# Keys chosen head by head beside alternating query and expert tiles, in a two-layer transformer with product-key experts

## What was changed

In `route` the queries' tiles and expert tiles alternate: each half slab holds two query tiles, the next two expert tiles, and four turns of the loop do 16 of each. VectorE ranks a head's two lists and chooses for this head in all four token blocks; the one-hot comparison and the product with the keys' numbers are done in bf16 pairs. The softmax of all heads, the experts' numbers and the gates follow once (`chosen`). Of the other 16 expert tiles the first layer does 12 ahead of the choices' transposes and 4 behind them; the second does 8 ahead of them and 8 in quarters, one quarter with each of the 32 spread groups. In the first layer no modulation slab is computed ahead of the spread and twelve are inside it. The slabs in memory are laid out in the new order.

```diff
-ADA_AHEAD, ADA_ROUND = 4, 2
+ADA_AHEAD, ADA_ROUND = 0, 3
...
+LATE = (CK - 4, CK - 2 * ROUNDS)
...
+        cand = part(ring, NRING, TB * NCAND).rearrange("p (b n) -> p b n", b=TB)
+        cand2 = part(ring, NRING + 448, TB * NCAND).rearrange("p (b n) -> p b n", b=TB)
+
+        twice = part(ring, NRING + 896, TB * K * 2).bitcast(BF16).rearrange("p (l k u) -> p l k u", k=K, u=2)
+        onehot = part(ring, NRING + 1024, 1024).bitcast(BF16).rearrange("p (l n) -> p l n", l=2 * TB)
+        picked = part(ring, NRING + 2048, 1024).bitcast(BF16).rearrange("p (l n) -> p l n", l=2 * TB)
...
-                with pe.Fori(0, N_WQ // PAIR) as it:
+
+                with pe.Fori(0, PH // 2) as it:
                     pair = it + first // PAIR
 
                     def key_scores(g):
 
-                        pe.wait_ge(mm_free, pair * 8 + (g + 1 + 4))
-
-                        pe.wait_ge(key_free, it * 8 + (layer * HP + g + 1))
-                        bank = tps if g % 4 < 2 else obk
+                        pe.wait_ge(mm_free, pair * 8 + (4 * (g // 2) + g % 2 + 1 + 4))
+
+                        pe.wait_ge(key_free, it * 4 + (layer * HP + g + 1))
+                        bank = tps if g < 2 else obk
                         for tb in range(TB):
-                            s = pe.matmul(bank[:, g % 2, tb * P:(tb + 1) * P], qT[:, g % 4, tb * P:(tb + 1) * P],
+                            s = pe.matmul(bank[:, g % 2, tb * P:(tb + 1) * P], qT[:, g, tb * P:(tb + 1) * P],
                                           sub_keys(it, g), start=True, stop=True)
                         s.then_inc(key_done, 1)
 
-                    for g in range(8):
-                        if g % 2 == 0:
-                            half_landed(g // 2, pair)
-                        bank_free(pair * 8 + g)
-                        transposed_tile(g // 4, g % 4, hT)
-                        if g:
-                            key_scores(g - 1)
-                    key_scores(7)
+                    for a in range(2):
+                        half_landed(2 * a, pair)
+                        for j in range(2):
+                            bank_free(pair * 8 + (4 * a + j))
+                            transposed_tile(a, j, hT)
+                        half_landed(2 * a + 1, pair)
+                        for j in range(2):
+                            key_scores(2 * a + j)
+                            bank_free(pair * 8 + (4 * a + 2 + j))
+                            expert_tile(a, 2 + j)
+
+            def expert_tile(k, j, of=range(DC)):
+
+                for c in of:
+                    at = j * D + c * P
+                    m = pe.matmul(proj[:, j, 0:DT], wring[:, k, at:at + P], hT[:, c, GB * P:T],
+                                  start=(c == 0), stop=(c == DC - 1))
+                if c == DC - 1:
+                    m.then_inc(mm_done, 1)
+
+            def more_tiles(first, a, b):
+
+
+                for t in range(a, b):
+                    n = 4 * first + 2 * HP + t - HP
+                    if t % 2 == 0:
+                        half_landed(n // 2 % 4, n // 8)
+                    bank_free(n)
+                    expert_tile(n // 4 % 2, n % 4)
...
-            def first_dots(layer, first):
-
-
...
-            def experts(layer, first, job):
+            def choices(layer, job):
 
                 pe.wait_ge(key_free, layer * HP + HP + 4)
                 pe.wait_ge(choice_set, layer + 1)
                 for b in range(TB - GB):
-                    transposes(job + b, [choice[:, b, c, :] for c in range(3)])
+                    transposes(job + b, [choice[:, GB + b, c, :] for c in range(3)])
+
+            def experts(layer, first, job):
+
                 pe.wait_ge(tr_free, job + 2)
...
-                            modulation(ADA_AHEAD + r * ADA_ROUND + g // 4, g % 4)
+                            for n in range(4 * ADA_ROUND * g // RGROUPS, 4 * ADA_ROUND * (g + 1) // RGROUPS):
+                                modulation(ADA_AHEAD + r * ADA_ROUND + n // 4, n % 4)
                 else:
-                    with pe.Fori(0, ROUNDS) as it:
-                        for g in range(RGROUPS):
-                            spread_group(it * RGROUPS + (layer * CHUNKS * SGROUPS + g), g % 2)
+                    for g in range(SGROUPS):
+
+                        t, quarter = LATE[1] + g // 4, g % 4
+                        n = 4 * S_WQ2 + HP + t
+                        if quarter == 0:
+                            if t % 2 == 0:
+                                half_landed(n // 2 % 4, n // 8)
+                            bank_free(n)
+                        expert_tile(n // 4 % 2, n % 4, range(2 * quarter, 2 * quarter + 2))
+                        spread_group(g + CHUNKS * SGROUPS, g % 2)
...
+                all_read(first)
...
             route(0, S_WQ1)
-            first_dots(0, S_Z1)
+            more_tiles(S_WQ1, HP, LATE[0])
+            choices(0, TR_T1)
+            more_tiles(S_WQ1, LATE[0], CK)
             pe.wait_ge(c_silu, 1)
             pe.wait_ge(in_bias, 16)
-            pe.wait_ge(z_act, CK + 4)
-            for n in range(ADA_AHEAD):
-                for quarter in range(4):
-                    modulation(n, quarter)
+            all_read(S_ADA)
             experts(0, S_EXP1, TR_T1)
...
-            first_dots(1, S_Z2)
+            more_tiles(S_WQ2, HP, LATE[1])
+            choices(1, TR_T2)
             experts(1, S_EXP2, TR_T2)
...
+            def route(layer, first, func):
+
+                with act.Fori(0, PH // 2) as it:
+                    for j in range(8):
+                        act.wait_ge(mm_done, it * 8 + (4 * first + j + 1))
+                        g, t = 2 * (j // 4) + j % 4, 2 * (j // 4) + j % 4 - 2
+                        if j % 4 < 2:
+                            act.wait_ge(key_done, it * 4 + (layer * HP + g + 1))
+                            act.activation(qT[:, g, :], proj[:, j % 4, :], ACT.Copy).then_inc(mm_free, 1)
+                        else:
+                            act.activation(first_z[:, bass.ds(it * 4 + t, 1), :].rearrange("p i t -> p (i t)"),
+                                           proj[:, j % 4, 0:DT], func).then_inc(mm_free, 1)
...
+                more_gelus(first, HP, LATE[layer] - 2, func)
+                gates(layer)
+                more_gelus(first, LATE[layer] - 2, LATE[layer], func)
...
+                        if layer and g % 4 == 0 and (g or not opening):
+                            t = LATE[1] + 2 * it + g // 4 - 1
+                            more_gelus(first, t, t + 1, func)
...
+            def choose(h):
+
+
+                s = tops[:, :, 2 * h:2 * h + 2, :]
...
-            def key_numbers(tb, m):
-
-                ids = topi[:, tb, :, :].rearrange("p (h c) k -> p h c k", c=2)
-                op, arg = ((ALU.logical_shift_right, 4), (ALU.bitwise_and, 15))[m]
-                link(v.tensor_single_scalar(half_u, posu, arg, op))
-                link(v.tensor_copy(half_f, half_u))
-                link(v.tensor_tensor(onehot, bcast(half_f, 3, grid), iota2[:, 0:K, 0].unsqueeze(1).unsqueeze(1).to_broadcast(grid),
-                                     ALU.is_equal))
-                link(v.tensor_tensor(onehot, onehot, bcast(ids[:, :, m, :], 2, grid), ALU.mult))
-                link(v.tensor_reduce(idf[:, m, :, :] if tb < GB else by_head(choice[:, tb - GB, m, :]), onehot, AX, ALU.add))
-
-            def by_head(t):
-                return t.rearrange("p (h k) -> p h k", h=PH)
...
+                link(v.scalar_tensor_tensor(posu, pos_row, 0.0, pos_f, ALU.max, ALU.add))
+
+                v.tensor_single_scalar(half_u[:, :, 0, :], posu, 4, ALU.logical_shift_right)
+                link(v.tensor_single_scalar(half_u[:, :, 1, :], posu, 15, ALU.bitwise_and))
+                v.tensor_copy(twice.rearrange("p (b c) k u -> p b (c k) u", c=2),
+                              bcast(topu[:, :, 2 * h:2 * h + 2, :].rearrange("p b c k -> p b (c k)"), 3, [P, TB, 2 * K, 2]))
+                link(v.tensor_copy(half_b, half_u.rearrange("p b c k -> p (b c k)")))
+                pairs = [P, TB * K, K, 2]
+                link(v.tensor_tensor(onehot.rearrange("p l (q j u) -> p (l q) j u", j=K, u=2),
+                                     bcast(in_pairs(half_b), 2, pairs), bcast(iota2[:, 0:K, :], 1, pairs), ALU.is_equal))
+                lists = [P, 2 * TB, K // 2, 2 * K]
+                link(v.tensor_tensor(picked.rearrange("p l (q n) -> p l q n", q=K // 2),
+                                     onehot.rearrange("p l (q n) -> p l q n", q=K // 2),
+                                     bcast(twice.rearrange("p l k u -> p l (k u)"), 2, lists), ALU.mult))
+                for m in range(2):
+                    i = v.tensor_reduce(choice[:, :, m, h * K:(h + 1) * K].rearrange("p b (q u) -> p b q u", u=2),
+                                    picked.rearrange("p (b c) (q j u) -> p b c q u j", c=2, j=K, u=2)[:, :, m, :, :, :], AX, ALU.add)
+                link(i)
+
```

(162 more changed lines are left out.)

36 lines of the change are left out of this document (11 added, 25 removed).

## The computation

```python
def peer(h, wq, subkeys, u, v):
    B, S, D = h.shape
    T = B * S
    ht = h.reshape(T, D)
    q = (ht @ wq).reshape(T, P_HEADS, 2, P_DKH)
    s = jnp.einsum('thcd,hcnd->thcn', q, subkeys).astype(jnp.float32)
    s1, i1 = lax.top_k(s[:, :, 0], P_TOPK)
    s2, i2 = lax.top_k(s[:, :, 1], P_TOPK)
    cand = (s1[..., :, None] + s2[..., None, :]).reshape(T, P_HEADS, P_TOPK * P_TOPK)
    sc, ci = lax.top_k(cand, P_TOPK)
    e = jnp.take_along_axis(i1, ci // P_TOPK, axis=-1) * N_KEYS + jnp.take_along_axis(i2, ci % P_TOPK, axis=-1)
    g = jax.nn.softmax(sc, axis=-1)
    ...
    ub = jnp.take(u, eb, axis=0)
    z = jnp.einsum('thkd,td->thk', ub, hb)
    a = (jax.nn.gelu(z.astype(jnp.float32)) * gb).astype(hb.dtype)
    return jnp.einsum('thk,thkd->td', a, jnp.take(v, eb, axis=0))

def second_block(x, c, w_ada, b_ada, ...):
    ada = jax.nn.silu(c) @ w_ada[l] + b_ada[l]
    sh1, sc1, g1, sh2, sc2, g2 = jnp.split(ada, 6, axis=-1)
    h = modulate(rms_norm(x, norm1_pre[l]), sh1, sc1)
    y = token_mixer(h, ...)
    x = x + g1[:, None, :] * rms_norm(y, norm1_post[l])
    h = modulate(rms_norm(x, norm2_pre[l]), sh2, sc2)
    y = peer(h, peer_wq[l], peer_subkeys[l], peer_u[l], peer_v[l])
    x = x + g2[:, None, :] * rms_norm(y, norm2_post[l])
```

## Baseline

| what | value |
|---|---|
| median of 3 runs | 3733.5 us (3733.19 to 3736.28) |
| the profiled execution: time / span | 3732.38 us / 3730.6 us |
| TensorE, VectorE, ScalarE, GpSimd busy | 90%, 62%, 33%, 19% |
| DMA over the span | 927.14 MB, mean 249 GB/s |
| first layer: queries from, expert tiles from | 395.3, 521.9 us |
| first layer: first two blocks' expert numbers, first spread matmul | 561.1 and about 589, 665.5 us |
| second layer: queries from, expert tiles from | 2461.7, 2586.8 us |
| second layer: choosing from, second block's numbers, transposes of the choices, first spread group's row product | 2599.0, 2654.0, 2711.2, 2716.3 us |
| one query tile, one set of key scores, one expert tile on TensorE | 6.87, 0.89, 110.5 / 32 = 3.45 us |
| ranking one list of keys on VectorE (525.88 less 520.73) | 5.15 us |
| one spread group; a quarter of a modulation slab, on TensorE | 0.72 (0.82 at half clock); 1.82 us |

### One profiled run, no edit

One profiled execution on the slowest core, in us unless ns is written; L12 is line 12 of the kernel. 1 busy time (PEld: TensorE's weight loads), 2 busy tenths in 40 slices (PEclk: granted clock), 3 DMA queues, 4 the chain that ended last, 5 costly groups with the idle time before them and its releaser, 6 DMA issues.

```text
span 3730.6 us, 48852 instructions
## 1 busy us (share of the span) xinstructions
PE 3351.8 (90%) x16134; PEld 1976.6 (53%) x16134; DVE 2306.1 (62%) x4758; ACT 1234.4 (33%) x3243; POOL 712.2 (19%) x602
## 2 busy tenths in 40 slices
PE   7987899888999999987998999979928899999997
PEld 3443467234666666653444544436824466666664
DVE  1063478877888876763123500057998788878777
ACT  1141111777554552001011100021277754555101
POOL 0000000322333333330000000000033233333332
PEclk9998999999999999998998999989958999999998
DMA  3100226899999999991111022212558899999997
GB/s 142 68 23 23 79 97 237 358 360 350 385 404 418 413 394 416 415 415 64 68 67 51 23 81 77 90 57 89 216 204 329 324 416 418 417 413 394 418 420 310
DMA packets 129922, 927.14 MB, mean 249 GB/s; under 512 B 14800, under 2 KB 15744, under 8 KB 18184
## 3 DMA queue, kind: packets, MB, share of 16 engines
q0 software_dynamic: 73728, 536.90, 35.5%
q1 hardware_dynamic: 52368, 377.51, 25.7%
q10 hardware_dynamic: 3704, 11.36, 0.8%
HBM read 923.59 MB, written 2.12 MB: 248 GB/s over the span
## 4 chain that ended last, share of the span: by engine, by line
PE 57%; DMA 15%; DVE 11%; issue 10%; ACT 5%; DVEq 1%; another core or an unknown queue 1%; POOL 1%; POOLq 0%; ACTq 0%
PE proj L442 18%; DMA ring<-in_experts,idx 14%; PE proj L434 10%; PE proj L663 10%; PE obk L654 7%; PE proj L620 6%; DVE xn L1398 3%; DVE ring L1381 2%; PE tps L605 2%; ACT hot L939 2%; PE proj L590 1%; PE tps L407 1%; ACT hot L943 1%; PE obk L763 1%
## 5 line engine op out<-in xcount | busy, mean ns | idle before, releaser
L663 PE MATMUL proj<-wring,hT 128*128 128x512 f32 x2048 | 962.0, 614 | 58.9 <-DVE hT L1436 56.2
L387 POOL DMA_INDIRECT ring<-in_experts,idx x512 | 681.9, 1332 | 1413.0 <-DVE xn L1398 1303.4
L1381 DVE SCALAR_TENSOR_TENSOR ring<-ring,xn 128x1024 f32<-128x1024 f32 x512 | 609.2, 1221 | 186.5 <-DMA ring<-in_experts,idx 185.9
L654 PE MATMUL obk<-hT,wring 128*128 128x256 f32 x3072 | 694.2, 379 | 0.0
L654 PEld LDWEIGHTS obk<-hT,wring 128*128 128x128 f32 x3072 | 583.5, 190 | 159.6 <-issue 88.2
L1398 DVE SCALAR_TENSOR_TENSOR xn<-ring,coef,xn 128x1024 f32<-128x1024 f32 x512 | 628.6, 1280 | 23.0 <-DVE coef L1388 0.8
L663 PEld LDWEIGHTS proj<-wring,hT 128*128 128x128 f32 x2048 | 381.4, 194 | 453.6 <-issue 385.6
L939 ACT ACTIVATE hot<-iotab,away 128x128 bf16<-128x128 bf16 x1856 | 567.4, 391 | 6.5 <-DMA ada_rows<-hT 6.4
L442 PE MATMUL proj<-hT,wring 128*128 128x512 f32 x1280 | 559.0, 594 | 9.3 <-DMA ring<-in_keys 5.2
L442 PEld LDWEIGHTS proj<-hT,wring 128*128 128x128 f32 x1280 | 241.4, 191 | 303.2 <-issue 303.2
L434 PE MATMUL proj<-wring,hT 128*128 128x512 f32 x768 | 331.5, 594 | 4.5 <-ACT hT L829 1.9
(11 more groups left out here) (234 smaller groups left out, 2170.8 us busy)
## 6 DMA issues: line engine op xcount, KB each, us to landing
wring<-in_slabs SPq DMA_DIRECT2D x356, 1024.0 KB
ring<-in_experts,idx POOLq DMA_INDIRECT x512, 9.6
x_res<-in_x SPq DMA_DIRECT2D x1, 2048.0 KB, 10.1
ring<-in_keys ACTq DMA_DIRECT2D x2, 1024.0 KB, 6.6
out<-x_res SPq DMA_DIRECT2D x4, 512.0 KB, 2.6
ring<-ada_rows ACTq DMA_DIRECT2D x1, 1536.0 KB, 6.5
ring<-in_norm_pre ACTq DMA_DIRECT2D x2, 512.0 KB, 6.3
ring<-ada_rows ACTq DMA_DIRECT2D x1, 1024.0 KB, 21.2
```

The lines of the kernel that those rows point to most:

```text
L387: pool.indirect_dma_start(rows[:, r, :], None, d[f"experts{layer + 1}"], bass.IndirectOffsetOnAxis(idx[:, k, r:r + 1], 0)).then_inc(row[r] ...
L654: m = pe.matmul(obk[:, j % 2, 0:DT], wring[:, k, at + c * P:at + (c + 1) * P], hT[:, c, GB * P:T], start=(c == 0), stop=(c == DC - 1))
L663: m = pe.matmul(proj[:, 2 * b + c, :], coef_t[:, j % 2, b * P:(b + 1) * P], wring[:, k, at + c * 512:at + (c + 1) * 512], start=False, sto ...
L1381: v.scalar_tensor_tensor(rows[:, r, 0:D], rows[:, r, 0:D], 1.0, xn[:, r % GB, :], ALU.mult, ALU.mult, accum_out=dots[:, r:r + 1]).then_inc ...
```

## Expected

TensorE was taken to bound the first routing stage, and VectorE's choices to hold TensorE 13.95 us in the second. Gains of 36 us (second layer) and 18 us (first) sum to 54, giving 3680 us, range 3656 to 3712.

## On the chip

Faster: a run takes 1.4% less time than it did.

The changed kernel takes 3682.9 us (3678.4 to 3684.3, 4 runs) against 3733.4 (3733.0 to 3736.3, 4 runs): a ratio of 0.9862 with a 95% interval of 0.9847 to 0.9878, about 50 us less. The profiled execution has a span of 3681.7 us against 3730.6. VectorE's busy time falls only from 2306.1 to 2283.8 us, TensorE's is about the same: the work is placed otherwise, hardly lessened.

What follows compares the result with a forecast made beforehand.

Steps and rivals of the forecast that it cites:

- The pace of a head: Routing: TensorE and VectorE each take 22.4 us per head; eight heads end about 184 us after the first scores.
- The estimate of 1.2 us: VectorE's choice for a head: each of two bf16 one-hot passes, from a row of 0.55 us for 768 elements.
- half of what 28 us leave beside 13.8: A head's other choice work, about 7.3 us: half a block's 28 us choice without its six passes.
- The second layer: Second routing stage: eight further tiles end at 2669, spread from about 2676 instead of 2712 to 2716; gain 36 us.
- That the spread stays bound by VectorE: Second layer's spread: VectorE busy 14.87 of 15 us; a quarter tile adds TensorE only 0.9 us per 3 us group.
- The first layer: First routing stage: tiles end at 632, spread about 31 us sooner, with twelve modulation rows inside; gain 18 us.
- 31 less 12: First layer: spread about 31 us sooner, less its lengthening from 101 to 113 us.
- the length of its spread: First layer's spread: TensorE 110 us, transfers 113 us for 47 MB at 420 GB/s, where the stage took 101.
- What the first layer's gain was for: First layer: spread follows the tiles about 31 us sooner, with twelve modulation rows inside instead of eight; gain 18 us.
- The shift of the later stages: Stages after the two routing stages keep their schedule and shift, so the gains sum to 54 us.

## Afterwards

### Why the prediction was right, and where a term was off

Forecast: 3680 us, a gain of 54. Measured: 3682.9, a gain of 50. The main cause is the second layer's routing stage, which became 41.8 us shorter (350.7 to 308.9 us from its first query to its first sum). There the spread (the 32 groups that make coefficients of the choices), bound by VectorE and 96 us long before and after, could start only when VectorE had chosen and TensorE had done its expert tiles. VectorE used to wait 53.4 us for key scores and then choose; now it chooses while the scores are made. So TensorE's wait of 13.95 us for the choices is gone, and the choices are ready early enough that eight tiles can move into the spread, which brings its start forward by another 28.3 us.

That the total came within 3 us is partly luck: the second layer was forecast 5.8 us too low and the first 7.3 us too high, and 2.9 us went in stages that the change doesn't touch.

- **The pace of a head**, forecast as 22.4 us on either engine. VectorE's eight heads took 183.6 us from the first ranking to the experts' numbers, 22.9 each; TensorE's took 22.4. The one-hot passes in bf16 took 1.23 and 1.22 us and the reductions 2 x 1.21, as estimated. The estimate of 1.2 us did not follow from the row given for it, though: 0.55 us for 768 elements, scaled to 2,048, would be 1.47. And half of what 28 us leave beside 13.8 is 7.1, not 7.3; both slips are small. Putting all query tiles ahead again, with the choices head by head, let TensorE run into a stall, with no free buffer for key scores, and cost 39.4 us (3722.3 us): the alternation is what makes choosing head by head free for TensorE. The Trainium skill, "VectorE: DVE Perf Modes", section "The perf-mode tier table", lists `tensor_tensor` over 2,048 elements at 2293 ns in float32 and 1224 ns in bf16, and `tensor_reduce` at the same rate in both. The trace agrees: 2292 and 1224 to 1226 ns, and 1214 ns for reductions of 1,024 elements, in bf16 and, in the kernel with float32 one-hots, in float32.
- **The second layer**, forecast as 36 us. The tiles ended 207.3 us after the first query, as forecast. The gain was 41.8 because the forecast left 7 us from the tiles' end to the spread's first row product, where 5.5 passed, and set its time against the earliest mark of the spread before and not against the same mark (2716.3). The other two parts were needed as well: with the one-hot passes in float32 the time was 3694.2 us, with no tiles inside the spread 3708.9. Taken away one at a time, the alternation, the bf16 passes and the tiles inside the spread cost this stage 18.7, 12.8 and 26.7 us, together more than the 41.8 gained, so they can't be added up. Choosing head by head is in every kernel but the one before the change; its own share is argued from the waits and not measured.
- **That the spread stays bound by VectorE** held: 96.0 us with tiles inside and without. TensorE's granted clock there was 0.50 without tiles and 0.66 to 0.83 with them, a mixture of 1.2 and 2.4 GHz, and made no difference. The Trainium skill, "TensorE: Matmul & The Clock Gate", section "What's actually happening", says that the default state is throttled and activity releases the throttle; the rows agree, as the engine was busy 5.5 of 20 us in the first case and 14.8 in the second.
- **The first layer**, forecast as 18 us, gave 10.7. (Its own terms, 31 less 12, give 19.) The failed term is the length of its spread, "TensorE then needs 110 us, and the transfers 113, where the stage took 101". The start came 30.9 us sooner, as forecast, but from there to the store of the modulation rows passed 119.9 us instead of 99.7. TensorE's part was right: it was busy 110.3 us, and waited 8.9 us for slabs. So were the bytes: 396 GB/s over 119.9 us are 47.5 MB. What was missed is that the transfers don't run full from the spread's start. In its first 10.3 us they ran at 113 and then 247 GB/s, and stood still from about 637 to 641 us: both slabs of the ring had landed, and the kernel loads the next only when TensorE is through with a whole one, at 644 us. From 655 us on they ran at 418. Set against 420 GB/s, that start loses 5.9 us, most of the 6.9 by which 113 us fell short. With half of these slabs' bytes the same stretch took 111.8 us, with TensorE busy for 110.8 of them.
- **What the first layer's gain was for** was also read wrongly. The forecast gave it to the four modulation slabs moved off TensorE's line; with them back ahead of the spread the kernel took 3684.9 us, and the store came only 2.0 us later, no more than this mark moves between kernels with the same first layer (754.6 to 757.1). Putting the choices' transposes behind TensorE's work as well, as before the change, moved the store by another 7.6 us, to 764.2. So most of it came from turning the choices early, which lets VectorE prepare the first groups and row products while TensorE is still at its tiles and slabs: from 619.0 us instead of 661.8.
- **The shift of the later stages**, forecast as whole, held within 3 us: 49.6 us were gained at the second layer's first sum and 48.9 at the end of the span.

### What to carry to other kernels

Where one engine makes lists and another consumes them slower than they come, put other work of the first engine between the lists, and let the consumer do its later step on each list as it comes; match the two paces per unit. Work moved into a stage that another engine bounds is free only until the moved work or its transfers become the bound; and when transfers may be the bound, count them from the time at which they can run full, not from the stage's start. Turn and hand over a small result as soon as it exists, ahead of the last long work of the engine that turns it.

### What was not expected of the hardware

TensorE at half clock (0.50) and at 0.66 to 0.83 gave the same stage length to 0.1 us, as the stage was VectorE's. With transfers at 420 GB/s, taking 12.6 MB away shortened the stage by 8.1 us, where 12.6 MB at 420 GB/s would be 30 us: beyond the 8.1 us TensorE, busy for 110.8 of 111.8 us, set the stage. Why the median fell by 15.4 us in that kernel, about 8 more than the stage shows, stays open: its profiled execution, the slowest of four, has a span only 4.8 us shorter. It multiplies by what lay in the ring in place of the weights that it leaves out, so its second layer works on other values; whether that matters for the time was not tried.
